# Four-block network on one core: the sparse attention mixer interleaved with its projections, its weights scaled on Pool

### Which function is being tuned?

```python
h = rms_norm(x, norm_mix_w[1]); mem_n = rms_norm(mem, mem_norm_w[1])
proj = h @ nsa_w_in                    # q 1024, six k/v of 256, gates 24, memory queries 512
kc = silu(windows(k_cmp) @ w1_k) @ w2_k    # 15 windows of 32 tokens, two key heads
vc = silu(windows(v_cmp) @ w1_v) @ w2_v
# for each of 8 query heads (4 to a key head):
p_c = masked_softmax(q @ kc.T * scale + bias(t - c_end), t >= c_end)
p_s = masked_softmax(q @ k_slc.T * scale + bias(t - t'), t >= t')
p_w = masked_softmax(q @ k_win.T * scale + bias(t - t'), t >= t')
o = gate0 * (p_c @ vc) + gate1 * (p_s @ v_slc) + gate2 * (p_w @ v_win)
# memory attention, 4 heads over 256 memory tokens
mo = softmax(qm @ k_mem.T * scale) @ v_mem
x = x + concatenate([o, mo]) @ w_out       # 1536 x 1024
x = x + conv_glu(rms_norm(x, norm_ffn_w[1]), ...)
```

### What was edited?

- The block is reordered. The projections of compressed keys, memory queries and compressed values come first (`nsa_a`, 6 slots), then the compression, then the rest (`nsa_b`, 6 slots). Gates, memory attention, the hidden products of the compression and compressed attention are placed between those slots. Keys and values of the two branches are stored in reverse token order.
- The two branches become twelve units of 512 score columns each (four heads by 128 keys, or two heads by 256), on a ring of four PSUM banks. The bias is no longer a product with the flip matrix: DVE adds it in the instruction that takes the scores out of PSUM, and PE runs the transposes of a unit two units behind its scores and the sums three behind.
- The multiplication by gate over total is done by Pool (GpSimd) once for each unit; DVE makes the factor.
- Half of the columns of the first two output-projection slots (memory and heads 0 to 3) are put behind the last units.
- Silu of the compression is made of exp on ACT and a sum, reciprocal and product on DVE.
- At the start PE runs 20 products of zeros, the first weight slot is asked for before the vectors, and neither ACT nor PE waits for the vectors before the squares.

```diff
-          ("mem_kv1", 4), ("nsa_in", 12), ("cmp_k", 2), ("cmp_v", 2), ("out1", 6), ("ffn1", 33),
+          ("mem_kv1", 4), ("nsa_a", 6), ("cmp_k", 2), ("cmp_v", 2), ("nsa_b", 6), ("out1", 6), ("ffn1", 33),
...
-UNITS = columns([("gated", 2), ("sparse", 10), ("latent", 4)])[0]
+UNITS = columns([("memory0", 2), ("memory1", 2), ("sparse", 12), ("latent", 4)])[0]
+
+SPARSE_AT = (8, 10, 20, 22, 0, 2, 4, 6, 12, 14, 16, 18)
...
+        self.banks = (2, 0, 1, 3)
+        kinds = [(g, branch, kind) for g in range(2) for branch in range(2) for kind in ("late0", "late1", "early")]
+        self.units = [self.unit(m, n, *kind) for n, kind in enumerate(kinds)]
+
+    def unit(self, m, n, g, branch, kind):
+
+        ring = n % 4
+        first = kind == "early"
+        at = (g * 4, g * 4 + 4) if first else (g * 4 + 2 * int(kind[-1]), g * 4 + 2 * int(kind[-1]) + 2)
+        half, count, keys = (0, 4, P) if first else (1, 2, S)
+        space = m.WRK[:, self.banks[ring], :]
+        area = lambda x: x[:, ring * 512:(ring + 1) * 512]
+        turned = area(m.SIDE[:, :, :].rearrange("p b t -> p (b t)")).rearrange("p (h k q) -> p h k q", h=count, q=P)
+        return Unit(space=space, view=heads(space, count), prob=heads(area(m.AR[4]), count),
+                    stats=m.tiny[:, 288 + 8 * ring:296 + 8 * ring], scale=1.0,
+                    gate=self.gates[:, half, at[0]:at[1], 1 + branch], turned=turned, group=2 * branch + g, half=half,
+                    bias=self.table[:, at[0]:at[1], P:P + keys], heads=at)
+
...
+    def add_out(name, u, first, blocks):
+        te.wait_ge(s.split, SLOTS[name][u] + 1)
+        te.wait_ge(s.mix_low, MIXED[name][0] + u + 1)
+        add_down(SLOTS[name][u], lambda kk: [x[:, (first + 2 * u + kk) % 12, :] for x in (m.XH, m.XL)], blocks)
+
+    def out_projection(name, norm, first=0, beside={}, half=0):
+
+
+        open_sums(range(2, 4) if half else range(4))
         slots = SLOTS[name]
         for u, n in enumerate(slots):
+            if u < half:
+                add_out(name, u, first, range(4, DK))
+                continue
...
+        project(SLOTS["nsa_a"], bank_free, "mix1", beside={1: raw_gates, 2: memory_values, 4: mem_scores(0), 5: mem_scores(1)})
+        te.wait_ge(s.copied, a0 + 4)
+        compress(0, 0, SLOTS["cmp_k"][0])
+        compress(0, 1, SLOTS["cmp_k"][1])
+        te.wait_ge(s.copied, a0 + 5)
+        compress(1, 0, SLOTS["cmp_v"][0])
+        mem_turn(0)
+        compress(1, 1, SLOTS["cmp_v"][1])
+        te.wait_ge(s.nsa_gate_exp, 1)
+        turn_hidden(0)
+
+        def bank_free_b(u):
+            if u == 0:
+                return (s.copied, a0 + 6)
+            return (s.cmp_silu, u) if u < 3 else (s.copied, b0 + u - 2)
+
+        def first_beside():
+            mem_half(0)
+            turn_hidden(1)
...
+        def second_beside():
+            mem_turn(1)
+            compressed()
+
+        def third_beside():
+            mem_half(1)
+            compressed_scores()
+
+        def last_beside():
+            te.wait_ge(s.cs_diff, 1)
+            turn_values(0)
+
+        project(SLOTS["nsa_b"], bank_free_b, None, ring=2,
+                beside={0: first_beside, 1: second_beside, 2: third_beside, 4: turn_compressed, 5: last_beside})
+
+        def scores(n):
+            u = w.units[n]
+            g, branch = u.heads[0] // 4, u.group // 2
+            keys = m.PROJ[:, 12 + 2 * branch + g, S - u.keys:S]
+            for h in range(u.count):
+                last = mm(u.view[:, h, :], w.q[:, u.heads[0] + h, u.half * P:(u.half + 1) * P], keys)
+            last.then_inc(s.scored, 1)
+
+        base = UNITS["sparse"][0]
+
+        def turn(n):
+            u = w.units[n]
+            kts = u.keys // P
+            te.wait_ge(s.shared, base + n + 1)
+            for h in range(u.count):
+                for kt in range(kts):
+                    at = h * kts + kt
+                    last = te.transpose(u.space[:, at * P:(at + 1) * P], u.prob[:, h, kt * P:(kt + 1) * P], ident)
+            last.then_inc(s.turned, 1)
+
+        def values(n):
+            u = w.units[n]
+            first = TT2 - u.keys // P
+            j = 2 * (u.group // 2) + u.heads[0] // 4
+            te.wait_ge(s.turned_copied, base + n + 1)
+            if j < 2 and n == 0:
+                te.wait_ge(s.vt_out, 1)
+            if j >= 2 and n == 3:
+                te.wait_ge(s.vt_out, 2)
+            for h in range(u.count):
+                for kt in range(u.keys // P):
+                    last = mm(w.out[:, u.heads[0] + h, u.half * P:(u.half + 1) * P], w.vtok[:, first + kt, j, :],
+                              u.turned[:, h, kt, :], False, True, skip_group_check=True)
+            if n in (5, 11):
+                last.then_inc(s.valued_out, 1)
 
         te.wait_ge(s.loaded["table"], 16)
-        te.wait_ge(s.nsa_q, 1)
-        te.wait_ge(s.vt_out, 1)
-        flip = m.c("flip")
-        for a in range(TT2):
-            y0 = 31 + P * (1 - a)
-            mm(w.sc[a], flip, w.table[:, :, y0:y0 + 16 * (NCMP - 1) + 1:16], skip_group_check=True)
-            for h in range(NH):
-                last = mm(w.sc[a][:, h, :], w.q[:, h, a * P:(a + 1) * P], w.kcT[:, h // 4, :], False, True,
-                          skip_group_check=True)
-            last.then_inc(s.cs, 1)
-            te.wait_ge(s.cs_prob, a + 1)
-            for h in range(NH):
-                last = te.transpose(m.WRK[0:NCMP, h // 4, (h % 4) * P:(h % 4 + 1) * P], w.pc[a][:, h, :], ident)
-            last.then_inc(s.cs_turned, 1)
-            te.wait_ge(s.cs_out, a + 1)
+        te.wait_ge(s.copied, b0 + 4)
+        scores(0)
+        te.wait_ge(s.copied, b0 + 5)
+        scores(1)
+        te.wait_ge(s.cs_out, 2)
         open_sums()
         for h in range(NH):
             last = mm(w.out[:, h, :], w.vc[:, h // 4, :], w.pcT[:, h, :], False, True, skip_group_check=True)
         last.then_inc(s.cs_sum, 1)
-
-        def scores(u):
-            if u.group == 4:
-                return memory_scores(u.space, w.qm, u.half)
-            g, y0 = u.group % 2, P * (1 - u.half)
-            block = (4 if u.group < 2 else 8) + g
-            for b in range(2):
-                mm(u.view[:, 2 * b:2 * b + 2, :], flip, w.table[:, g * 4 + 2 * b:g * 4 + 2 * b + 2, y0:y0 + u.keys],
-                   skip_group_check=True)
-            for h in range(4):
-                last = mm(u.view[:, h, :], w.q[:, g * 4 + h, u.half * P:(u.half + 1) * P], w.kvp[:, block, 0:u.keys],
-                          False, True, skip_group_check=True)
-            return last
-
-        def values(u):
-            if u.group == 4:
-                te.wait_ge(s.mixed, 2)
-                memory_sums(m.ACC[:, 0:2, :], w.mem_vtok, w.mem_PT).then_inc(s.valued_out, 1)
-                return
-            g, j = u.group % 2, u.group
-            for h in range(4):
-                mm(w.out[:, g * 4 + h, :], w.vtok[:, 0, j, :], w.PTs[:, h, 0, :], False, True, skip_group_check=True)
-                last = mm(w.out[:, g * 4 + h, P:S], w.vtok[:, 1, j, :], w.PTs[:, h, 1, P:S], False, True,
-                          skip_group_check=True)
-            if j >= 2:
-                last.then_inc(s.valued_out, 1)
-
-        attend(w.units, "sparse", scores, values)
+        te.wait_ge(s.vt_out, 1)
+        turn_values(1)
+        units = len(w.units)
+        for n in range(2, units + 3):
+            if n == 3:
+                te.wait_ge(s.vt_out, 2)
+            if n < units:
+                scores(n)
+            if n < units + 2:
+                turn(n - 2)
+            if n >= 3:
+                values(n - 3)
+            if n == units:
+                te.wait_ge(s.heads_out, 1)
+                open_sums(range(2))
+                add_out("out1", 0, 8, range(4))
+            if n == units + 1:
+                add_out("out1", 1, 8, range(4))
...
     te.wait_ge(s.made, 1)
-    te.wait_ge(s.loaded["vec"], 16)
-    te.wait_ge(s.loaded["first_cst"], 16)
+    for _ in range(5):
+        open_sums()
+    te.wait_ge(s.made, 2)
...
+        for u, slot in enumerate(SLOTS["nsa_a"]):
+            round_slot()
+            if u == 2:
+                ac.wait_ge(s.nsa_gate, 1)
+                ac.activation(w.gates_flat, m.WRK[:, 3, 0:48], ACT.Exp, scale=-1.0).then_inc(s.nsa_gate_exp, 1)
+            if u == 3:
+                memory_values(1)
+                window_high(0)
+            if u == 4:
+                window_high(1)
+            project_slot(u, slot, u)
+        round_slot()
+        mem_weigh(0)
+        round_slot()
+        mem_weigh(1)
+        ac.wait_ge(s.used, SLOTS["cmp_k"][1] + 1)
+        compressed_exp(0)
+        round_slot()
+        mem_copy(0)
+        round_slot()
+        ac.wait_ge(s.used, SLOTS["cmp_v"][1] + 1)
+        compressed_exp(1)
+        hidden(0)
+        for u, slot in enumerate(SLOTS["nsa_b"]):
+            round_slot()
+            if u == 1:
+                mem_half(0)
+                hidden(1)
+            if u == 2:
```

(196 more changed lines are left out.)

372 lines of the change are left out of this document (209 added, 163 removed).

### Where does the old version spend its time?

The page is one execution under the profiler, slowest core; times in us unless marked ns, Lnnn a source line. Parts: engine busy times, 40 slices in busy tenths (PEclk is TensorE's granted clock), DMA queues, the critical chain, the costliest instruction groups (busy, mean ns, idle before and its releaser), DMA issues.

```text
span 2214.3 us, 38028 instructions
## 1 busy us (share of the span) xinstructions
PE 2095.1 (95%) x16460; PEld 2025.9 (91%) x16460; DVE 1419.5 (64%) x2095; ACT 1038.9 (47%) x1602; POOL 146.3 (7%) x230
## 2 busy tenths in 40 slices
PE   7999999999977899999999998858999999999999
PEld 7999999999955899999999998738999899999999
DVE  5786478885523488888778778335666655555454
ACT  5564455455423455564445445234444544555443
POOL 0005001100000001101110110200000000000000
PEclk9999999999968999999999999879999999999999
DMA  6441348874400468868887884304776454444553
GB/s 237 153 153 39 131 189 307 302 262 172 174 36 0 181 231 307 304 225 317 308 300 254 304 303 173 115 0 155 257 257 232 156 184 179 152 153 152 175 187 134
DMA packets 74531, 434.48 MB, mean 196 GB/s; under 512 B 8435, under 2 KB 8579, under 8 KB 34300
## 3 DMA queue, kind: packets, MB, share of 16 engines
q1 hardware_dynamic: 46604, 329.79, 41.0%
q0 software_dynamic: 27472, 100.69, 13.8%
q10 hardware_dynamic: 288, 1.57, 0.2%
HBM read 430.95 MB, written 1.06 MB: 195 GB/s over the span
## 4 chain that ended last, share of the span: by engine, by line
PE 86%; DVE 9%; ACT 3%; DMA 1%; issue 1%; SPq 0%; ACTq 0%; DVEq 0%
PE WRK L481 57%; PE ACC L481 27%; DVE low L1626 2%; DVE AR L1648 1%; ACT AR L1277 1%; DVE PROJ L1812 1%; DVE AR L1790 1%; PE WRK L688 1%; DMA raw<-in_weights 1%; DVE XL L1643 1%; ACT high L1112 0%; ACT AR L1112 0%; ACT PROJ L1112 0%; DVE MRING L1703 0%; DVE tiny L1779 0%
## 5 line engine op out<-in xcount | busy, mean ns | idle before, releaser
L481 PE MATMUL WRK<-XH,high 128*128 128x256 f32 x3320 | 954.5, 287 | 28.4 <-DVE XL L1643 27.5
L481 PE MATMUL WRK<-XL,high 128*128 128x256 f32 x3320 | 946.0, 285 | 0.0
L481 PE MATMUL WRK<-XH,low 128*128 128x256 f32 x3320 | 945.7, 285 | 0.0
L1626 DVE TENSOR_TENSOR low<-raw,high 128x1024 fp32r<-128x1024 f32 x618 | 728.8, 1221 | 279.6 <-ACT high L1112 278.9
L1112 ACT ACTIVATE high<-raw 128x1024 fp32r<-128x1024 f32 x618 | 617.7, 1048 | 263.5 <-DMA raw<-in_weights 161.0
L481 PEld LDWEIGHTS WRK<-XH,high 128*128 128x128 f32 x3320 | 644.3, 194 | 38.1 <-issue 29.6
L481 PEld LDWEIGHTS WRK<-XL,high 128*128 128x128 f32 x3320 | 644.5, 194 | 1.5 <-issue 1.2
L481 PEld LDWEIGHTS WRK<-XH,low 128*128 128x128 f32 x3320 | 643.9, 194 | 0.0
L481 PE MATMUL ACC<-HIDH,high 128*128 128x256 f32 x1232 | 351.0, 285 | 1.1 <-DVE HIDL L1717 1.1
L481 PE MATMUL ACC<-HIDL,high 128*128 128x256 f32 x1232 | 348.6, 283 | 0.0
L481 PE MATMUL ACC<-HIDH,low 128*128 128x256 f32 x1232 | 348.6, 283 | 0.0
(11 more groups left out here) (278 smaller groups left out, 1770.1 us busy)
## 6 DMA issues: line engine op xcount, KB each, us to landing
raw<-in_weights SPq DMA_DIRECT2D x309, 1024.0 KB, 4.9
MRING<-in_wmod POOLq DMA_DIRECT2D x184, 512.0 KB, 5.2
PROJ<-bias_line POOLq DMA_DIRECT2D x1, 1536.0 KB, 8.7
cst<-in_cst SPq DMA_DIRECT2D x1, 1502.5 KB, 15.8
SIDE<-in_mem SPq DMA_DIRECT2D x4, 256.0 KB, 3.8
X<-in_x SPq DMA_DIRECT2D x1, 1024.0 KB, 11.0
SIDE<-in_mem POOLq DMA_DIRECT2D x1, 1024.0 KB, 5.3
SIDE<-in_ctx ACTq DMA_DIRECT2D x1, 1024.0 KB, 4.8
```

Source lines behind the costliest of these rows:

```text
L481: return te.matmul(out, lhsT, rhs, start=start, stop=stop, **kw)
L1626: last = ve.tensor_tensor(m.low[:, n % RAW, cols], m.raw[:, n % RAW, cols], m.high[:, n % HIGH, cols].bitcast(F32), ALU.subtract)
```

### How long did it take before?

| what | before |
|---|---|
| median of 3 runs | 2215.74 us (2213.6 to 2215.81) |
| profiled execution | 2215.64 us, span 2214.3 us |
| mean granted clock of PE | 0.965 |
| busy PE / DVE / ACT / POOL | 2095.1 / 1419.5 / 1038.9 / 146.3 us |

### What was predicted before the run?

The sparse stage was taken as bound by handshakes between PE, DVE and ACT and a PE partly at the lower clock. 59 us there and 1.5 us at the start gave 2215.7 - 60.5 = 2155 us, between 2141 and 2174 us.

### What happened to the run time?

Change in run time: -3.1%.

The kernel with the change takes 2146.0 us (median of 4 runs, 2145.53 to 2147.79) against 2214.67 us of the kernel before on the same chip: ratio 0.9694, interval 0.9677 to 0.9711, which is 68.7 us less. The forecast was 2155 us, between 2141 and 2174 us.

A forecast was written before the change was run, and what follows sets the result against it.

The forecast's parts named there:

- a deeper pipeline: Sparse block: the twelve units run three deep instead of one; no size of its own within the stage's 59 us.
- the placement between projection slots: Sparse block: compression, compressed and memory attention fall between projection slots that keep PE busy; no size of its own.
- Pool would neither help nor hurt: Units of the sparse block: Pool's product, 1.28 us, less than DVE's or PE's share, adds latency without setting the pace.
- the bias products that leave PE: Sparse block: dropping the flip products, 14.5 us, saves some 11 us of PE's 78 us at full clock, leaving about 67 us.
- this allowance: Sparse block: 17 us allowed for filling, draining and units in which the clock is still low.
- two units of PE work would cover the chain from scores to transposes: Units: that work is enough for the 5 us that maximum, exponential, factor and Pool need.
- The sparse block: From window additions to output projection: 143 us falls to some 84 us beyond the projections, 59 us less.
- The start: Start of the kernel: the earlier squares give perhaps another 1.5 us, with no row brought for it.

### Why was the prediction right?

It said that the sparse stage was bound by handshakes and by a PE at the lower clock, that a deeper pipeline and the placement between projection slots would remove most of that, and that Pool would neither help nor hurt. It gave 2155 us; 2146.0 us was measured, 68.7 us less than before, where it forecast 60.5 us less. Below, stage is the stretch from the norm of the sparse block's memory to the norm behind its output projection, in profiled executions: 285.5 us before, 221.7 us after.

- **Main cause.** The transposes of a unit stand two units behind its scores, so that PE hardly waits among the twelve units, and its clock stays up there. With the transposes put back to one unit behind the scores, and the sums with them, the kernel took 2183.8 us: 37.9 us of the gain in this stage were lost. PE then waited 31.8 us for Pool's products instead of 4.4 us, and its granted clock among the units fell from 1.00 to 0.70, so that a unit's scores took 1.72 us instead of about 0.88 us. Filling those waits with products of zeros gave 15 to 17 us back (14.7 us by the medians, 16.6 us by the ratios to the kernel before, 15.7 us in the stage). So in the new kernel the depth is worth about 38 us, some 15 us of it through the clock and 23 us through latency.
- **The clock is a cause of its own.** The kernel before, with zeros multiplied in its waits, took 2202.0 us against 2216.3 us: 14.3 us less while doing more. Its granted clock in compressed attention was 0.50, the level of 1.2 GHz throughout, and 0.79 among the units, a mix of the two levels, with gaps of 0.9 to 4.5 us ahead of the transposes of six units; with the fillers 0.73 and 0.93. The page "TensorE: Matmul & The Clock Gate" of the Trainium skill, section "What's actually happening", states that the array runs at 1.2 or 2.4 GHz and that activity lifts it to the higher level. The traces agree: the same scores take 1.72 us in one run and 0.88 us in the other.
- **Work.** The prediction took 11 us for the bias products that leave PE. One product of 128x512 for each of the twelve units, put back, cost 10.6 us (9.9 us in the stage), so the size of this term came out, but in part by luck. In nine pitches in the middle of the units eight of these products, 6.9 us of PE's time, cost only 4.6 us (3.21 us a unit instead of 2.70 us); at the start of the units 2.8 us went to a lower clock, which the kernel without the products does not show there. The sum also took less work off PE than the traces show: work at full clock fell by 14.3 us in the stage, not by 11 us.
- **The handshakes.** Of the idle time and the time lost to the lower clock the prediction let 17 us stand. In the stage of the kernel after, a little wider than the stretch that it summed, they are 11.6 + 6.6 = 18.2 us, of 67.7 us before. So this allowance, for which the prediction brought no row, was the right size. It said that two units of PE work would cover the chain from scores to transposes. That is nearly so: PE had about 2.3 us of work a unit and still waited for Pool's product in seven of twelve units, 4.4 us in all.
- **Memory attention between the slots.** Taken out of the projections and put behind them it cost 11.3 us by the medians and 8.3 us in the stage. The prediction had it inside one sum with the rest.
- **Pool.** It was said to add latency and not to set the pace. With the product on DVE instead, the kernel took 2147.8 us, ratio 0.9704 (0.9686 to 0.9721) against 0.9694 (0.9677 to 0.9711) with Pool: no difference that these runs can show. Pool took 1.04 us, not 1.28 us, and DVE 0.69 us; DVE had room, busy 18.0 of 29 us with the product on Pool and 25.4 of 30 us with it on DVE. The page "GPSIMD Engine Reference" of the Trainium skill, section 3.1, advises DVE for elementwise work, with a ratio of 1.96 at 2048 elements; here, at 512 elements with a broadcast factor, the ratio is 1.04 / 0.69 = 1.5, and neither place costs time that these runs can show: in the middle of the units they come every 2.70 us with Pool and every 2.73 us with DVE.
- **The sizes that were off.** Two terms of the sum were too small. The sparse block gave 63.8 us and not 59 us: 3.3 of these 4.8 us are the work just named, the rest idle time and clock. The start gave 4.1 us and not 1.5 us: the first product of a weight began at 15.15 us instead of 17.38 us. ACT squared the first inputs from 3.94 us instead of 9.12 us, and the sums of squares took 3.62 us instead of 5.17 us behind the products of zeros. At the second norm the lead was 2.6 us; 1.4 us more came in the 45 us after it, at a granted clock of 0.96 instead of 0.93. No run took the start apart.
- **What stays open.** The parts do not have to add up, for each was undone alone and in the new kernel. By their stages they give 37.9 + 9.9 + 8.3 = 56 us of 63.8 us, but 38 us is what the distance of two is worth to twelve small units with a product on Pool, not a share of the gain: with one unit of distance these units, half of two output slots among them, take 90.7 us, while the ten units of the kernel before, memory attention among them, took 88.2 us. The ring of four banks was not tried apart from the distance. The rest, compressed attention between the slots, the compression between two groups of projections and half of two output slots behind the last units, was not tried apart. A wait of 4.6 us of PE on DVE's copy of the last heads stands at the end of the units, behind the rounding of a weight slot (3.4 us on ACT and DVE in the chain of waits at 664.2 to 667.7 us). Behind it the granted clock is 0.50 to 0.63 from 668 to 675 us, and the output projection loses 2.8 us to that.

### What carries over to other kernels?

In a stage where PE, DVE, ACT and Pool hand small tiles around, first count how many units of PE work lie between scores and transposes against the latency of the chain between them: here 2.9 us alone stood in the way at one unit of distance, and a second unit of distance was worth 38 us. Read idle time together with the granted clock, for PE also worked slower in the stretches in which it waited; multiplying zeros in the waits is a test of a few lines that shows how much of the loss is clock (14 to 17 us in both kernels here). Once the chain is nearly hidden, moving an elementwise product from one idle enough engine to another changes nothing, while work added to PE is paid for the most part: two thirds of it in the middle of these units. And look at where in a stage a cost falls before calling its sum explained: the bias products cost what was forecast, but a quarter of it was the clock.

### What did the runs show of the hardware?

- The low clock added to the price of waiting: for the shorter pipeline 12 to 20 us had been expected and 37.9 us were measured, 15 to 17 us of them clock. Its waits among the units were of 2.9 us at most. In that run a unit's scores, 512 columns in fp32, took 1.72 us at the low level against 0.88 us at the high one.
- Products of zeros in bf16, 128x512, raise the granted clock: six of them in each of ten waits brought one stretch from 0.50 to 0.73 and the next from 0.79 to 0.93, and the kernel became 14.3 us faster.
- Pool's product of 128x512 with a factor broadcast along the columns took 1.04 us in all twelve calls, while DVE ran beside it; products with a mask tile of the same size took 1.28 to 1.38 us in the kernel before.
- The granted clock can be low while PE never waits. In the kernel after it is 0.50 from 596 to 602 us with PE busy throughout, right behind 32 products with 15 columns, and products of 128x256 start every 0.21 us instead of every 0.12 us. With the bias products on PE it is 0.50 to 0.56 from 624 to 630 us, again with PE busy throughout, from the second half of sixteen products with 15 rows on; in the kernel after the same sixteen products take 3.7 us, and the clock stays at 1.00 through them and behind them. The rows of the kernel after (start, us, engine and line):

```profile
592.28 4.19 PE L502 MATMUL WRK<-STATE,PROJ 128*128 128x15 f32 x32
...
596.88 0.41 PE L502 MATMUL WRK<-XH,low 128*128 128x256 f32 x1
...
602.26 0.28 PE L502 MATMUL WRK<-XL,high 128*128 128x256 f32 x1
```
